# A fused hybrid layer on eight cores: attention's end, the up-projections and the last two norms in another order

**Trace summary.** How to read it: one execution, slowest core, us unless ns; L and a number is a source line. 1 busy time by engine, 2 the same in 40 slices (tenths; PEclk the granted TensorE clock), 3 DMA queues, 4 the chain that set the end, 5 groups by cost and what they waited for, 6 DMA issues and landing times.

```text
span 1300.2 us, 18827 instructions; the slowest of 8 cores (1266.1 to 1300.2 us)
## 1 busy us (share of the span) xinstructions
PE 1260.3 (97%) x8365; PEld 1230.6 (95%) x8365; DVE 451.2 (35%) x809; ACT 214.9 (17%) x475; POOL 337.0 (26%) x113
## 2 busy tenths in 40 slices
PE   8799999999999999999999989999999999899997
PEld 7799999999999999999999989999899896899997
DVE  6642424242333333332424378016541213310001
ACT  6501010000000010101010243321123122110000
POOL 0542242423324252433425444211230000000000
PEclk9899999999999999999999989999998898888889
DMA  9110011010101101010110101100149432457762
GB/s 274 60 66 33 33 40 58 33 66 33 66 33 51 48 33 66 34 65 33 59 40 34 65 34 57 66 33 33 44 147 296 177 103 93 162 195 231 229 216 97
DMA packets 18976, 114.82 MB, mean 88 GB/s; under 512 B 2216, under 2 KB 4648, under 8 KB 5968
## 3 DMA queue, kind: packets, MB, share of 16 engines
q1 hardware_dynamic: 18896, 113.63, 26.2%
HBM read 111.89 MB, written 1.73 MB: 87 GB/s over the span
## 4 chain that ended last, share of the span: by engine, by line
PE 91%; DVE 4%; ACT 1%; POOL 1%; DMA 1%; issue 1%; SPq 0%; DVEq 0%; ACTq 0%; POOLq 0%
PE ps L589 20%; PE ps L591 20%; PE ps L590 20%; PE ps L738 18%; PE ps L685 2%; PE ps L687 2%; PE ps L686 2%; PE ps L763 2%; PE ps L834 1%; DMA raw<-ffn 1%; POOL wlo L570 1%; DVE htmp L1288 1%; PE ps L777 1%; DVE h_lo L1313 1%; PE ps L845 1%
## 5 line engine op out<-in xcount | busy, mean ns | idle before, releaser
L589 PE MATMUL ps<-h_hi,whi 128*128 128x344 f32 (+2 forms) x1216 | 390.8, 321 | 3.4 <-DVE wlo L1320 1.9
L591 PE MATMUL ps<-h_hi,wlo 128*128 128x344 f32 (+2 forms) x1216 | 388.3, 319 | 0.0
L590 PE MATMUL ps<-h_lo,whi 128*128 128x344 f32 (+2 forms) x1216 | 388.2, 319 | 0.0
L589 PEld LDWEIGHTS ps<-h_hi,whi 128*128 128x128 f32 x1216 | 229.2, 188 | 5.7 <-issue 3.6
L590 PEld LDWEIGHTS ps<-h_lo,whi 128*128 128x128 f32 x1216 | 228.9, 188 | 0.8 <-issue 0.5
L591 PEld LDWEIGHTS ps<-h_hi,wlo 128*128 128x128 f32 x1216 | 229.2, 189 | 0.0
L566 POOL TENSOR_TENSOR whi<-raw,con 128x2048 fp32r<-128x2048 f32 x31 | 111.9, 3609 | 428.7 <-PE ps L591 428.7
L570 POOL TENSOR_TENSOR wlo<-raw,whi 128x2048 fp32r<-128x2048 f32 (+1 forms) x39 | 180.0, 4614 | 125.0 <-ACT whi L1218 122.6
L1353 DVE SCALAR_TENSOR_TENSOR x<-ps,x 128x344 f32<-128x344 f32 x264 | 136.1, 516 | 96.2 <-PE ps L591 96.0
L1337 DVE TENSOR_TENSOR ps<-ps,rstd 128x688 f32<-128x688 f32 x66 | 58.2, 882 | 296.5 <-PE ps L591 296.4
L591 PE MATMUL ps<-act_hi,wlo 128*128 128x344 f32 x432 | 138.8, 321 | 0.0
(11 more groups left out here) (257 smaller groups left out, 1278.8 us busy)
## 6 DMA issues: line engine op xcount, KB each, us to landing
own_w<-ownw SPq DMA_DIRECT2D x55, 1024.0 KB, 5.8
raw<-ffn SPq DMA_DIRECT2D x32, 1024.0 KB, 4.8
raw<-mixw SPq DMA_DIRECT2D x9, 1024.0 KB, 4.9
x<-xT SPq DMA_DIRECT2D x2, 1376.0 KB, 19.0
x<-xT SPq DMA_DIRECT2D x2, 688.0 KB, 8.3
kc<-kc_in SPq DMA_DIRECT2D x1, 1152.0 KB, 19.1
vc<-vc_in SPq DMA_DIRECT2D x1, 1152.0 KB, 21.6
raw<-mixw SPq DMA_DIRECT2D x1, 1056.0 KB, 4.9
```

Of the source, the lines that this page charges most:

```text
L589: pe.matmul(out, w_hi, x_hi, start=start, stop=False)
L590: pe.matmul(out, w_hi, x_lo, start=False, stop=False)
L591: return pe.matmul(out, w_lo, x_hi, start=False, stop=stop)
```

**Timings so far.**

| | us |
|---|---|
| median of 3 executions | 1291.14 |
| lowest, highest | 1290.33, 1313.46 |
| profiled execution, its device time | 1302.22 |
| its span on the slowest core (core 4) | 1300.2 |
| spans of cores 0 to 3 | 1269.5, 1274.3, 1273.4, 1266.1 |
| spans of cores 4 to 7 | 1300.2, 1295.4, 1269.7, 1272.9 |
| mean granted TensorE clock, cores 0 to 3 | 0.981, 0.977, 0.980, 0.983 |
| mean granted TensorE clock, cores 4 to 7 | 0.958, 0.959, 0.981, 0.981 |

**Task.**

```python
def hybrid_layer(x, pos, C0, n0, m0, win_kv, ...):
    x = x + 0.5 * swiglu(rmsnorm(x, g_ffn1), w1_gate, w1_up, w1_down)
    h = rmsnorm(x, g_mix)
    z = h @ w_in                                  # queries, keys, values, gates of both branches
    ...
    hm, (C, n, m) = mlstm_scan(qm, km, vm, ig_log, lf, C0, n0, m0)
    hm = hm * lax.rsqrt(jnp.mean(hm * hm, axis=-1, keepdims=True) + EPS)
    hm = hm.reshape(B, S, M_WIDTH) * g_mhead * jax.nn.sigmoid(og)
    y_m = hm @ w_up_m
    ...
    y_a = (softmax-weighted sum of three windowed attentions) @ w_up_a
    merged = jax.nn.sigmoid(gm) * y_m + jax.nn.sigmoid(ga) * y_a
    x = x + merged @ w_out
    x = x + 0.5 * swiglu(rmsnorm(x, g_ffn2), w2_gate, w2_up, w2_down)
    return x, (C, n, m), new_kv

# after the layer
y_prompt, y_sample = rmsnorm(xp, g_final), rmsnorm(xs, g_final)
```

**Modification.**

- The loop over the heads keeps its last two gate units for later: one stands ahead of `keys_turn`, one behind `heads_turn`. The order behind the loop becomes keys turned, sample values, state sum, outputs turned, heads turned. VectorE computes the head variances and scales ahead of the last attention output. The turned heads go to banks 4 and 6 instead of 2 and 3.
- The sample's state work stands between the units of the attention up-projection, which begins behind the last gate unit. The sigmoid of the last gate pair is an instruction of its own, and units from the up-projections on use another bank.
- Norm 6: ScalarE copies each block of x, times its gain, into `h2` as soon as the block is there. The second feed-forward's matmuls read this, and their two results (gate and up) are multiplied by the norm's factor in one instruction of VectorE (`scale_sums`) before ScalarE's Silu.
- Norms 6 and 7: VectorE adds the squares of blocks 0 to 6; TensorE sums that total and the last block's squares in two matmuls instead of eight. Norm 6's two stand in the middle of the first feed-forward unit.
- Norm 7: ScalarE's gained copies of x go to `yst`; two VectorE instructions of four blocks each multiply by the factor, and two stores replace eight.

```diff
@@ -101,7 +101,9 @@
 
 
 def bank_of(n):
-    return n % 2 if INDEX[("o", 0)] <= n < INDEX[("up", 0, 0)] else n % 4
+    if n >= INDEX[("up", 0, 0)]:
+        return (n + 1) % 4
+    return n % 2 if n >= INDEX[("o", 0)] else n % 4
 
 
 def slab_of(n):
...
@@ -465,6 +470,11 @@
         def norm_source(m, k):
             return x[:, m % 3, k, :] if m < 6 else xo[:, k, :]
 
+        def y_half(i):
+            return slice(KT // 2 * i, KT // 2 * (i + 1))
+
+        own_total = htmp[:, 0, 0:OWN]
+
         def ka_columns(u):
 
             g, c = u[1], u[2]
@@ -534,10 +544,10 @@
             sp_.dma_start(c_out, csb[:]).then_inc(stored, 16)
             sp_.wait_ge(cs_ready, H)
             sp_.dma_start(cs_out, cs[:]).then_inc(stored, 16)
-            for k in range(KT):
-                sp_.wait_ge(y_ready, k + 1)
-                sp_.dma_start(y_out[:, k], yst[:, k]).then_inc(stored, 16)
-            sp_.wait_ge(stored, 16 * (2 * G + 3 + 2 + KT))
+            for i in range(2):
+                sp_.wait_ge(y_ready, i + 1)
+                sp_.dma_start(y_out[:, y_half(i)], yst[:, y_half(i)]).then_inc(stored, 16)
+            sp_.wait_ge(stored, 16 * (2 * G + 3 + 2 + 2))
 
         @block.gpsimd
         def _(pool):
@@ -604,14 +614,13 @@
                     mm = pe.matmul(bank(7, CW), ones, ssum[:, m % 2], start=True, stop=True)
                 mm.then_inc(sum_full, 1)
 
-            def own_sum(m, k):
-
-                if k == 0:
-
-                    pe.wait_ge(std_ready, m)
-                i = 8 * (m - 6) + k
-                pe.wait_ge(sq_ready, 32 + i + 1)
-                pe.matmul(bank(7, OWN), ones, sq[:, i % 2, 0:OWN], start=(k == 0), stop=(k == KT - 1)).then_inc(sq_free, 1)
+            def own_sum(m):
+
+                pe.wait_ge(std_ready, m)
+                pe.wait_ge(own_added, (KT - 2) * (m - 5))
+                pe.matmul(bank(7, OWN), ones, own_total, start=True, stop=False)
+                pe.wait_ge(own_squared, KT * (m - 5))
+                pe.matmul(bank(7, OWN), ones, sq[:, (KT - 1) % 2, 0:OWN], start=False, stop=True).then_inc(sum_full, 1)
 
             def pair(q, sum_of=None, sum_at=KT // 2):
 
...
@@ -732,6 +741,8 @@
                     sl, i = divmod(t, 16)
                     if i == 0:
                         pe.wait_ge(own_in[sl % OWN_RING], 16 * (sl // OWN_RING + 1))
+                    if sum_of is not None and k == KT // 2:
+                        own_sum(sum_of)
                     if ready:
                         pe.wait_ge(*ready(k))
                     w = own_w[sl % OWN_RING // 2][:, sl % 2, i * P:(i + 1) * P]
@@ -896,11 +907,10 @@
 
             def heads_turn():
                 pe.wait_ge(hs_ready, 1)
-                pe.wait_ge(cs_ready, H)
                 for h in range(H):
-                    pe.transpose(ps[:, 2, P * h:P * h + P], hn[:, 0, h, 0:DK], ident)
+                    pe.transpose(ps[:, 4, P * h:P * h + P], hn[:, 0, h, 0:DK], ident)
                 for h in range(H):
-                    mm = pe.transpose(ps[:, 3, T * h:T * h + T], hn[0:T, 1, h, 0:DK], ident8)
+                    mm = pe.transpose(ps[:, 6, T * h:T * h + T], hn[0:T, 1, h, 0:DK], ident8)
                 mm.then_inc(xt_full, 1)
 
             pe.wait_ge(con_in, 16)
@@ -969,47 +979,48 @@
                 else:
                     sample_turn()
                     ml_sample_values()
-                fill(2)
                 if h < H:
+                    fill(2)
                     att_values(h)
-                else:
-                    sample_values()
+            fill(1)
             keys_turn()
+            sample_values()
+            state_sum()
             outputs_turn()
-            state_sum()
+            heads_turn()
+            fill(1)
+
+            def up_attention(d):
+                own_unit(INDEX[("up", d, 1)], lambda k: yaT[:, k, :])
+
+            pe.wait_ge(ya_ready, 1)
+            for d in range(4):
+                up_attention(d)
             sample_keys_turn()
+            up_attention(4)
+            up_attention(5)
             sample_state_sum()
-
-            pe.wait_ge(ya_ready, 1)
+            up_attention(6)
+            up_attention(7)
+            pe.wait_ge(cs_ready, H)
             for d in range(KT):
-                own_unit(INDEX[("up", d, 1)], lambda k: yaT[:, k, :])
-            heads_turn()
-            pe.wait_ge(ml_done, 2 * H)
-            for d in range(KT):
-                own_unit(INDEX[("up", d, 0)], lambda k: oT[:, k, :])
+                own_unit(INDEX[("up", d, 0)], lambda k: oT[:, k, :], (lambda k: (ml_done, 2 * k + 2)) if d == 0 else None)
             for d in range(KT):
                 own_unit(INDEX[("out", d)], lambda k: mg[:, k, :], (lambda k: emptied(INDEX[("up", k, 0)])) if d == 0 else None)
-                if d > 0:
-                    own_sum(6, d - 1)
-            own_sum(6, KT - 1)
 
             for f in range(FT):
                 for i in range(2):
-                    own_unit(INDEX[("ffn", f, i)], lambda k: h2[:, k, :], (lambda k: (h2_ready, k + 1)) if f == 0 else None)
+                    first = f == 0 and i == 0
+                    own_unit(INDEX[("ffn", f, i)], lambda k: h2[:, k, :], (lambda k: (h2_ready, k + 1)) if first else None,
+                             6 if first else None)
             for d in range(KT):
                 own_unit(INDEX[("down", d)], lambda k: act2[:, k, :], (lambda k: emptied(INDEX[("ffn", k, 1)])) if d == 0 else None)
-                if d > 0:
-                    own_sum(7, d - 1)
-            own_sum(7, KT - 1)
+            own_sum(7)
 
         @block.scalar
         def _(act):
             def square(m, k):
-                if m >= 6:
-                    i = 8 * (m - 6) + k
-                    act.wait_ge(*((sq_free, i - 1) if i >= 2 else (sq_added, 28)))
-                    dst = sq[:, i % 2, 0:OWN]
-                elif k == 0:
+                if k == 0:
 
                     if m >= 4:
                         act.wait_ge(sum_full, m - 1)
@@ -1021,11 +1032,26 @@
                     dst = sq[:, i % 2, :]
                 if m < 3:
                     act.wait_ge(x_in[m], 16)
-                elif 3 <= m < 6:
+                else:
                     act.wait_ge(acc_free, 24 * (FFN_ITERS - 1) + 8 * (m - 3) + k + 1)
-                elif m >= 6:
-                    act.wait_ge(*emptied(INDEX[("out" if m == 6 else "down", k)]))
                 act.activation(dst, norm_source(m, k), ACT.Square).then_inc(sq_ready, 1)
+
+            def own_square(m, k):
+                if k == 0 and m == 7:
+                    act.wait_ge(sum_full, m)
+                elif k == 1 and m == 7:
+                    act.wait_ge(sum_full, m)
+                elif k >= 3:
+                    act.wait_ge(own_added, (KT - 2) * (m - 6) + k - 2)
+                act.wait_ge(*emptied(INDEX[("out" if m == 6 else "down", k)]))
+                dst = own_total if k == 0 else sq[:, k % 2, 0:OWN]
+                act.activation(dst, xo[:, k, :], ACT.Square).then_inc(own_squared, 1)
+
+            def own_raw(m, k):
+
+                n = C_G + 8 * (m - 4) + k
+                ins = act.activation((h2 if m == 6 else yst)[:, k, :], xo[:, k, :], ACT.Copy, scale=con[:, n:n + 1])
+                ins.then_inc(h2_ready if m == 6 else yst_ready, 1)
 
             def squares(m, k0=0, k1=KT):
                 for k in range(k0, k1):
@@ -1033,7 +1059,7 @@
 
             def root(m):
                 w = norm_width(m)
-                act.wait_ge(*((sum_full, m + 1) if m < 6 else (sq_free, 8 * (m - 5))))
+                act.wait_ge(sum_full, m + 1)
 
                 if 3 <= m < 6:
                     act.wait_ge(gates_scaled, Q_LAST + 2 * (m - 2))
@@ -1085,7 +1111,10 @@
             def empty(n):
                 u = UNITS[n]
                 b = bank_of(n)
-                act.wait_ge(proj_full, n + 1)
+                if u[0] == "ffn":
+                    act.wait_ge(sums_scaled, u[1] + 1)
+                else:
+                    act.wait_ge(proj_full, n + 1)
                 if u[0] == "km":
                     ins = act.activation(kmT[:, u[2], chunk(u[1])], bank(b, CW), ACT.Copy, scale=DK ** -0.5)
                 elif u[0] == "vm":
@@ -1245,21 +1274,30 @@
                 att_copy(h)
                 if h < H:
                     ml_square(h)
-                fill(2)
-            act.wait_ge(*emptied(INDEX[("gate", KT - 1, 1)]))
+                    fill(2)
             sample_squares()
+            act.activation(nmx[:], eps, ACT.Sqrt)
+            fill(1)
             act.wait_ge(var_ready, 1)
             act.activation(var[:], var[:], ACT.Sqrt, bias=eps, scale=1.0 / DK).then_inc(std_h_ready, 1)
-            act.activation(sg[:], sg[:], ACT.Sigmoid).then_inc(sig_ready, 1)
+            act.wait_ge(*emptied(INDEX[("gate", KT - 2, 1)]))
+            act.activation(sg[:, 0:KT - 1], sg[:, 0:KT - 1], ACT.Sigmoid).then_inc(sig_ready, 1)
```

(90 more changed lines are left out.)

**Outcome.** The edit saved 1.1% of the run time.

| | before | after |
|---|---|---|
| median, timed side by side, us | 1302.3 | 1277.63 |
| lowest, us | 1290.33 | 1274.66 |
| ratio, with 95% interval | | 0.9886 (0.985 to 0.9921) |
| spans of the cores at a clock of at least 0.978, median, us | 1270.5 (80 spans) | 1256.6 (8 spans) |

The kernel is faster by 1.1%, 14.7 of 1291 us (10 to 19 us by the interval). The two medians lie further apart (24.7 us) since in many executions the cores of a die run at a lower granted clock whatever the kernel, which the ratio leaves out and the last line too: of every execution it takes only the cores whose mean granted clock was 0.978 or more ("high-clock cores"). It gives 13.9 us, and is used for the experiments as well. The 80 spans of the kernel before were taken on the chip of four of the six experiments; on the chip of the other two (gate units back, filled gap) it had 1270.6 us in 12 spans.

What follows compares the result with a forecast made beforehand. TensorE was taken to bound the kernel from the end of attention to the last store. The terms 3.5 + 2 + 4.4 + 1.6 + 0.4 gave about 12 us less: 1279 us, 0.9% less, between 1269 and 1287.

Steps and rivals of the forecast that it cites:

- Bound by TensorE, the rest has slack: End of attention to last store: TensorE bounds; work moved to VectorE and ScalarE is paid only where TensorE waits for it.
- Attention's end, 3.5 us of idle time: Behind attention: the new order covers the chains and takes 3.5 us of the 4.3 us TensorE idles on core 1.
- Attention's end, 2 us by the clock: Third stretch at attention's end, granted clock 0.68: fewer gaps may raise the clock, bringing another 2 us back.
- Norm 6, 4.4 us: Ahead of the second feed-forward: seven sum matmuls fewer, 1.6 us, and 2.8 us less between last block and first matmul.
- Norm 7's sums, 1.6 us: At norm 7, behind the second feed-forward: seven sum matmuls fewer save 1.6 us.
- The last products and stores, 0.4 us: Kernel's end: two wide products save under 1 us, the larger last store lands later and gives part back; 0.4 us.
- The other side, a denser TensorE at a lower clock: Second feed-forward, slowest die: denser TensorE gets a lower clock, costing more than the gaps gave, about 1297 us; no separate chance.

Runs made afterwards that it cites:

- gate units back: Kernel after with the last two gate units back inside the loop over the heads, rest of the new order kept: 1309.81 us median, high-clock cores 1257.0 us.
- filled gap: Kernel after with norm 6's factor ahead of the second feed-forward again, plus eight useless matmuls in that gap: 1305.71 us median, high-clock cores 1261.0 us.

**Why the prediction's direction and time held and two of its terms did not.**

The forecast was 12 us less, made of five terms; measured are 14.7 us by the ratio, and 14.6 us on core 6 between the first sample score and the end. The interval of the ratio (10 to 19 us) holds 12 as well; that terms were mis-sized is seen in the traces. The kernel came out at 1277.63 us where 1279 was forecast. That they lie so near is in part luck: the forecast set out from 1291.14 us, and the same kernel, timed side by side with the changed one, had a median of 1302.3. The main cause is that TensorE, which bounds this kernel, no longer waits: from the sample scores to the second feed-forward its idle time fell from 8.05 us to 0.29 us. 5.2 us of that go by the new order behind attention (with that order alone on the kernel before, the high-clock cores fell from 1270.5 to 1264.65 us; with only that order undone they rose from 1256.6 to 1262.35), 2.6 us by reading x instead of the normed x in the second feed-forward (with norm 6's factor put ahead of the feed-forward again, 2.7 us of idle time came back). Twelve sum matmuls fewer, 0.23 us each, are another 2.8 us, the wide products and stores at the end 1.65 us, and the rest is mostly clock.

- **Bound by TensorE, the rest has slack.** Right. VectorE and ScalarE took over the squares' sum, the copies of x and the scaling of 22 pairs of results, and from the mLSTM up-projection to the last update of x TensorE waits nowhere.
- **Attention's end, 3.5 us of idle time: too small, 5.2 us.** This is the larger miss. The forecast read 4.3 us of idle time on core 1 and took most of it. Core 1 was the wrong core: it worked at half clock just ahead of a wait, and a wait for a chain on other engines shrinks when TensorE arrives later. Its wait for VectorE to read the first attention up-projection results was 0.6 us, core 6's 1.8 us. In the two traces with the old order the four cores with a granted clock of 0.54 over the matmuls of the mLSTM state's sum ahead of it all wait 0.6 us there, the other twelve 1.8; up to the mLSTM up-projection core 6 idles 5.5 us, core 1 4.26. And the new order left only 0.29 us of it, where the forecast kept 0.8. Holding back a gate unit as a cover, which the forecast named beside the reordering, is the small part: with the last two gate units put back into the loop only 0.9 us of idle time returned.
- **Attention's end, 2 us by the clock: the right way, 1.3 us.** Counted over all cores of the traces, the old order has 6.6 us at half clock in this part (16 cores, 3.4 to 13.7), the new one 4.05 (48 cores, 0 to 6.8). The difference, 2.6 us or about 1.3 us at half speed, is all in stretches that begin 25 us or more behind the first sample score, among or behind the waits: 10 of the 16 cores have one there, none of the 48. That is the forecast's reason, fewer gaps and a higher clock. The rest begins 11 to 13.5 us behind it, under or just behind the sample's mLSTM matmuls of 8 rows, is 4.05 us on average with either order, and is there or not from core to core in traces of one kernel. Core 6 by itself fell by 6.9 us in this part, 5.2 of it idle time; its other 1.7 us are of that second kind, and so luck of the core.
- **Norm 6, 4.4 us: right, with a part left out.** Seven sum matmuls (1.6 us) and the gap (3.25 us) gave 4.84 us from the mLSTM up-projection to the feed-forward, less 0.46 us for the new sums inside it. Left out was the half clock behind the gap. With norm 6's factor ahead of the feed-forward again, the gap's own price was 3.1 us and every core then ran 3 to 3.5 us at half clock, 1.8 us more; with the same gap filled with useless matmuls the half clock was gone on all eight cores and the feed-forward 1.5 us shorter. In the kernel before five of eight cores paid this, in the kernel after none. The Trainium skill tells of such a kernel in "TensorE: Matmul & The Clock Gate", section "HAM oscillation — how this bites in real kernels": its TensorE waits about 3 to 5 us for a transfer between groups of matmuls, is throttled again and begins the next group at half clock. The trace agrees in the effect, 0.50 behind the gap and 1.00 once it is filled; the idle time here was shorter, 0.7 and 2.0 us.
- **Norm 7's sums, 1.6 us: right.** On core 6 the feed-forward up to the last update of x fell by 1.2 us, which is 1.6 less the 0.46 of norm 6's sums.
- **The last products and stores, 0.4 us: too small, 1.65 us. This is the step that failed in its reasoning.** The forecast was that the wide products save under 1 us and that the larger last store lands later and gives part of it back. The wide products are 0.9 us shorter (2.26 us for eight, 1.36 for two), and a larger store does land about 0.6 us later after its issue (2.2 to 2.3 us to the end of the span instead of 1.7). But the products did not set the end; the queue that issues the stores did, a term that the forecast had at nothing. Eight issues take 3.64 us and end 1.77 us behind the last product; with two the last issue ends 2.3 us sooner. With eight products and stores put back, the part from the last update of x to the end took 8.25 us instead of 6.5. The eight small stores, of 544 bytes per partition each, averaged about 140 GB/s, with the DMA engines 0.1 to 0.2 busy between bursts; the two of 2176 bytes ran at 365 to 423. The Trainium skill gives 512 bytes as the least transfer for full rate ("DMA: Bandwidth & Descriptors", section "Specifications"); the small pieces lie just above it. The trace does not quite agree: they took 20.1% of the 16 engines' time in 9.3 us, 30 us in all, the wide ones 19.7% in 7.4 us, 23 us for the same bytes. That is about 0.8 of the wide ones' rate while an engine works, and there the measurement decides; the rest of the low average is the pause between issues.
- **The other side, a denser TensorE at a lower clock.** It did not come: in the kernel after all eight cores are at 1.00 from the output projection to the last update of x. In the trace of the kernel before two cores had a lower one there (0.81 on cores 4 and 5). But four cores had it as well with only the old order put back (two of them in the last 14 to 20 us alone), two with only the gate units put back and two with only the eight stores put back, so its absence is not shown to be the change's doing.

**What to carry to other kernels.**

When one engine bounds a kernel, list its waits by what they wait for and find, for each, work that needs nothing from that chain and can be issued over it; here reordering steps that already existed took 5.2 us of 1270 out, and holding work back for cover only 0.9. Apply a norm's factor to the results instead of the operand, so that the matmuls need not wait for the sum. Read the idle time of several cores before pricing it, and on those at full clock: on a core at half clock the same chains look shorter. Count, behind a gap of TensorE, the stretch at half clock that may follow it: here 1.5 to 1.8 us behind 2.7 us of idle time. And at the end of a kernel, look at when the last store is issued, not only at when its data are ready: here eight issues ended 1.77 us behind the last product.

**What the runs showed of the hardware.**

- A gap of 2.7 us in two pieces (0.7 and 2.0 us) ahead of a dense stage brought 3 to 3.5 us at half clock on 8 of 8 cores, beginning within 1.6 us of the stage's start; gaps as long in the kernel before did so on 5 of 8 cores, and in the kernel before with the new order on 3 of 8. Eight matmuls of constants in the second piece of the gap, with 0.7 us still idle, prevented it on 8 of 8.
- A matmul stage slowed by the half clock shortened the wait behind it: 0.6 us on the four cores with a clock of 0.54 over the state's sum, 1.8 us on the other twelve.
- Two stores of 272 KB finish 560 KB sooner than eight of 68 KB: 1.7 us from the last update of x to the end. The issues of the eight come 0.47 us apart on their queue, with one burst of data each.
